# Two-layer hybrid attention trunk on eight cores: where layer 1's first projections and a sequence's second slab's projections stand in the instruction order

## The edit

First part. The eight `xout` of layer 1's slab 0, its two `absorb` and its rotary tables move from the last slab's gate products to those of the slab before; their load starts one slab earlier and has seven staging buffers in place of three. Between the last slab's gate products come, two tiles at a time, layer 1's first projections (c_q, c_kv, k_rope, the four banded key tiles), with the latent sums and row. The gates of that slab take two PSUM banks of their own. The last slab's sums of squares over chunks 4 to 7 come after, behind the first latent gate tile. A part of the clearing of attention buffers on POOL moves earlier; four weight loads move by seven places.

Second part. For slabs 1 and 5 of each layer, the first list of `project_steps` now goes on to the first query tile. So values, rotary keys, latent norm, keys, latent transposes and latent query products stand beside the banded part of the attention of slab 0 or 4, and no longer after it.

```diff
+        late = [(0.4, 0.0, [("fsum", 0, NG - 1, c) for c in range(4, 8)] + [("fstat", 0, NG - 1)])]
+        one += z(T_GB) + late + norm + z(T_GB + 1) + krt[0] + krt[1] + z(T_GB + 2) + ltr + lq[0] + z(T_GB + 3) + lq[1] + lq[2]
...
+    elif n == 0:
+        two = va[0] + lq[3] + lr[0] + q[0] + q[1] + lr[1] + tables + va[1] + q[2] + va[2] + q[3] + va[3] + g[0] + g[1] + g[2] + g[3]
...
     steps, cut = one + two, len(one)
+    if n % NSL == 1:
+        cut = min(i for i, s in enumerate(steps) if s[2] and s[2][0][:4] == ("z", l, n, T_QA))
...
+def first_projections():
+
+    def z(tile):
+        return [("z", 1, 0, tile, 0), ("z", 1, 0, tile, 1)]
+
+    return [z(T_CQ), z(T_CQ + 1), z(T_CKV), z(T_KR) + [("lsum", 1, 0)], z(T_KA),
+            z(T_KA + 1) + [("lrow", 1, 0)], z(T_KA + 2), z(T_KA + 3)]
...
+        if l == 0 and n == NG - 2:
+            put(i, ("xout", 1, 0, c))
+            if c in (2, 4):
+                put(i, ("absorb", 1, c // 2 - 1))
+            if c == 5:
+                put(i, ("tables", 1, 0))
         if l == 0 and n == NG - 1:
-            put(i, ("xout", 1, 0, c))
+            put(i, *first_projections()[c])
...
-                    put(i + 6 + 2 * k, ("w1", 4 * n - 10 + k))
+                    put(i + (6 if n == 4 else 13) + 2 * k, ("w1", 4 * n - 10 + k))
...
-            steps += [("pads",), ("xload", 1, 1)]
+            steps += [("xpow", 1, 1), ("pads", 1), ("xload", 1, 1)]
...
+            if s[:3] == ("gate", 0, NG - 1):
+                take(s, 4, LAST_BANKS)
```

More of the change, by code:

```diff
@@ L38 @@
 WIDE_BANKS = (2, 3, 0, 1)
+LAST_BANKS = (2, 3)
 EMB_BANKS = (4, 5)
@@ L399, in project_steps @@
     absorb = [(0.25, 0.0, [("absorb", l, kc)]) for kc in range(2)]
-    one = absorb + [(0.0, 0.0, [("tables", l, 0)])] if l > 0 and n == 0 else []
+    one = []
     start = l == 0 and n == 0
@@ L415, in project_steps @@
     else:
-        one += z(T_CQ) + z(T_CQ + 1) + z(T_GB) + z(T_CKV) + va[0] + z(T_GB + 1) + sums + z(T_KR) + row + z(T_GB + 2) + va[1] + z(T_GB + 3)
+        late = [(0.4, 0.0, [("fsum", 0, NG - 1, c) for c in range(4, 8)] + [("fstat", 0, NG - 1)])]
+        one += z(T_GB) + late + norm + z(T_GB + 1) + krt[0] + krt[1] + z(T_GB + 2) + ltr + lq[0] + z(T_GB + 3) + lq[1] + lq[2]
     if start:
@@ L419, in project_steps @@
         two += k[3] + lr[0] + q[0] + q[1] + lr[1] + q[2] + q[3] + g[0] + g[1] + g[2] + g[3]
+    elif n == 0:
+        two = va[0] + lq[3] + lr[0] + q[0] + q[1] + lr[1] + tables + va[1] + q[2] + va[2] + q[3] + va[3] + g[0] + g[1] + g[2] + g[3]
     else:
-        two = (va[0] + krt[0] + va[1] + krt[1] if n > 0 else krt[0] + krt[1]) + norm + va[2] + va[3]
+        two = va[0] + krt[0] + va[1] + krt[1] + norm + va[2] + va[3]
         two += k[0] + ltr + k[1] + lq[0] + lq[1] + k[2] + lq[2] + lq[3] + k[3] + lr[0] + q[0] + q[1] + lr[1] + tables + q[2] + q[3]
@@ L430, in project_steps @@
             squares, sums, row, out = (end - 56, end - 46), (end - 50, end - 40), end - 36, (end - 26, end - 10)
+        if l == 1 and n == 0:
+            out = end - 24, end - 10
         put = {out[c // 4] + c % 4: (0.0, 0.0, ("xout", l, n + 1, c)) for c in range(8)}
@@ L437, in project_steps @@
         else:
-            more = {end - 46: ("xpow", l, n + 1), end - 43: ("xrow", l, n + 1)}
+            more = {6: ("xrow", l, 1)} if n == 0 else {end - 46: ("xpow", l, n + 1), end - 43: ("xrow", l, n + 1)}
         for i, s in more.items():
@@ L485, in wide_steps @@
         put(i + 1, ("emit", l, n, c))
-        put(i + 4, ("fsum", l, n, c))
+        if (l, n) != (0, NG - 1) or c < 4:
+            put(i + 4, ("fsum", l, n, c))
         if l == 0 and n + 4 < NG and c % 2 == 1:
             put(i + 10, ("hload", l, n + 4, c // 2))
-        if l == 0 and n == NG - 2:
+        if l == 0 and n == NG - 3:
             if c == 0:
@@ L497, in wide_steps @@
             put(i, ("bias", 1, 1))
+        if l == 0 and n == NG - 2:
[4 more added lines that the diff above has]
+                put(i, ("tables", 1, 0))
         if l == 0 and n == NG - 1:
-            put(i, ("xout", 1, 0, c))
+            put(i, *first_projections()[c])
         if c == 7:
-            put(i + 4, ("fstat", l, n))
+            if (l, n) != (0, NG - 1):
+                put(i + 4, ("fstat", l, n))
             if n + 2 < NG:
                 put(i + 2, ("emb", l, n + 2))
+            if l == 0 and n == NG - 2:
+                put(i + 3, ("pads", 0))
             if l == 0 and n in (4, 5):
                 for k in range(4):
-                    put(i + 6 + 2 * k, ("w1", 4 * n - 10 + k))
+                    put(i + (6 if n == 4 else 13) + 2 * k, ("w1", 4 * n - 10 + k))
             if n < 2:
@@ L561, in banks @@
     table = {}
-    turn = [0, 0, 0, 0]
+    turn = [0, 0, 0, 0, 0]
     wide = False
@@ L587, in banks @@
                 wide = True
-            if wide:
+            if s[:3] == ("gate", 0, NG - 1):
+                take(s, 4, LAST_BANKS)
+            elif wide:
                 take(s, 1, WIDE_BANKS)
@@ L761, in xstage @@
             if l == 1 and n == 0:
-                return MXf[:, 1024 + c % 3 * 1024:2048 + c % 3 * 1024].bitcast(F32)
+                return scf(c - 3) if 3 <= c < 7 else MXf[:, 1024 + c % 7 * 1024:2048 + c % 7 * 1024].bitcast(F32)
             return xsf(c % 4)
@@ L769, in xstage_sem @@
                 return f"x1_{c}"
-            return f"xm{c % 3}" if l == 1 and n == 0 else f"xs{c % 4}"
+            return f"xm{c % 7}" if l == 1 and n == 0 else f"xs{c % 4}"
         def xnext(l, n, c):
@@ L775, in xnext @@
                 return c + 4 if n > 1 and c < 4 else None
-            k = 3 if n == 0 else 4
+            k = 7 if n == 0 else 4
             return c + k if c + k < 8 else None
@@ L933, in tensor_program @@
                         pe.wait_ge(*C.at("aproj", l, n, "sq", 2))
-                        m = pe.matmul(PS[bank][:, 4 + j:5 + j], ptv(5)[:, j * 128:(j + 1) * 128], ones_b[:, 0:1], True, True)
+                        sq = SQ[:, 2, :] if l > 0 else ptv(5)
+                        m = pe.matmul(PS[bank][:, 4 + j:5 + j], sq[:, j * 128:(j + 1) * 128], ones_b[:, 0:1], True, True)
                     m.then_inc(*C.up("psum", *s))
@@ L1191, in scalar_program @@
                         ac.wait_ge(*C.at("dproj", l, n, tile))
-                        ac.act(ptv(5), scf(4), AF.Square).then_inc(*C.up("aproj", l, n, "sq", 2))
+                        ac.act(SQ[:, 2, :] if l > 0 else ptv(5), scf(4), AF.Square).then_inc(*C.up("aproj", l, n, "sq", 2))
                     elif tile >= T_GB or T_GA <= tile < T_CQ:
@@ L1712, in pool_program @@
                         po.dma(wuv[:], w_uv_d[1]).then_inc(*C.landed("wuv", 1))
-                elif kind == "pads":
+                elif kind == "pads" and s[1] == 0:
+                    po.wait_ge(*C.at("awide", "fsq", 0, NG - 2, 7))
+                    for k in range(4):
+                        po.wait_ge(*C.at(f"st0_{k}", 0, NG - 2, 2 * k + 1))
+                    alone()
+                    po.fill(qav[64:128, :, 0, :], 0.0).then_inc(*C.up("gmem", "qa0", 1))
+                    before[0] = C.at("gmem", "qa0", 1)
+                    alone()
+                    po.fill(qav[0:64, :, 1, :], 0.0).then_inc(*C.up("gmem", "qa", 1))
+                    before[0] = C.at("gmem", "qa", 1)
+                elif kind == "pads" and s[1] == 1:
                     po.wait_ge(*C.at("pwide", "gate", 0, NG - 1, 7))
@@ L1721, in pool_program @@
                     po.wait_ge(*C.at("awide", "fsq", 0, NG - 1, 7))
[L1722 to L1729, removed]
                     for k in range(4):
@@ L1819, in sync_program @@
                     else:
-                        for c in range(3 if n == 0 else 4):
-                            if n == 1:
+                        for c in range(7 if n == 0 else 4):
+                            if n == 0 and c >= 3:
+                                sp.wait_ge(*C.at("pwide", "out", 0, NG - 2, 7))
+                            elif n == 1:
                                 sp.wait_ge(*C.at("pwide", "gate", 0, NG - 1, 7))
```

## The computation

```python
# BATCH 16, SEQ 2048, D_MODEL 1024, DEPTH 2; 8 banded heads of 64, 4 latent heads of 128+64
for i in range(DEPTH):
    xn = rmsnorm(h, norm_mix[i])
    z = xn @ w_in[i]          # [A q | A k | A v | A gate | B c_q | B c_kv | B k_rope | B gate], 3008 columns
    o_a = chunked_relpos_attention(q_a, k_a, v_a, rel_bias[i])    # own 64-frame chunk and the 8 before it
    o_b = mla_attention(c_q, c_kv, k_rope_raw, g_q[i], w_uq[i], g_kv[i], w_ukv[i], cos, sin)
    # inside: rmsnorm(c_q) @ w_uq, rmsnorm(c_kv) @ w_ukv, rope, block-causal mask
    mixed = concat([o_a * silu(gate_a), o_b * silu(gate_b)])
    h = h + mixed @ w_out[i]
    gate = sigmoid(rmsnorm(h, norm_ple[i]) @ w_pg[i] + b_pg[i])
    h = h + (p[i] @ w_pe[i]) * gate
return rmsnorm(h, norm_final)
```

## Where the time went without the edit

| | |
|---|---|
| time, median of 3 runs | 2024.14 us (2023.55 to 2025.42) |
| the profiled execution | 2026.05 us |
| its span, slowest core | 2024.5 us |
| PE busy | 1911.7 us (94%) |
| DVE busy | 1257.4 us (62%) |
| ACT busy | 1228.9 us (61%) |
| POOL busy | 168.8 us (8%) |
| PE's share of the chain that ended last | 81% |

### Its profile

The page is one execution under the profiler, slowest core; times in us unless marked ns, Lnnn a source line. Parts: engine busy times, 40 slices in busy tenths (PEclk is TensorE's granted clock), DMA queues, the critical chain, the costliest instruction groups (busy, mean ns, idle before and its releaser), DMA issues.

```text
span 2024.5 us, 36669 instructions; the slowest of 8 cores (2011.7 to 2024.5 us)
## 1 busy us (share of the span) xinstructions
PE 1911.7 (94%) x14267; PEld 1043.6 (52%) x14532; DVE 1257.4 (62%) x2725; ACT 1228.9 (61%) x2333; POOL 168.8 (8%) x416
## 2 busy tenths in 40 slices
PE   5889999998999999999989999999999999999996
PEld 2355565654556564444434455555445555555453
DVE  4666655456665544675767757564766755376868
ACT  2466585855658576766634475666546657676664
POOL 5000000000000000001120000000000000000000
PEclk9999999999999999999989999999999999999998
DMA  9422212121211193747742211111211208355523
GB/s 182 125 87 89 64 53 68 46 66 58 90 50 49 38 253 109 230 161 175 183 127 66 76 35 58 49 48 36 74 61 38 61 24 202 129 153 169 163 78 120
DMA packets 84790, 199.43 MB, mean 99 GB/s; under 512 B 9750, under 2 KB 26890, under 8 KB 82058
## 3 DMA queue, kind: packets, MB, share of 16 engines
q1 hardware_dynamic: 75050, 167.19, 25.5%
q0 software_dynamic: 9568, 29.89, 8.7%
HBM read 172.27 MB, written 52.03 MB: 111 GB/s over the span
## 4 chain that ended last, share of the span: by engine, by line
PE 81%; DVE 8%; ACT 5%; DMA 3%; issue 2%; POOL 1%; POOLq 0%; DVEq 0%; SPq 0%
PE psa L104 79%; ACT sb_pt L111 3%; DMA sb_w<-w_in 2%; PE psa L107 1%; DVE sb_pt L115 1%; DVE sb_sc L115 1%; ACT sb_sc L111 1%; DVE sb_mx L123 1%; DVE sb_hb L123 1%; POOL sb_rwc L115 1%; DVE sb_qa L126 1%; DVE sb_sg L123 1%; DMA sb_rb<-rows 1%; DVE sb_pt L123 0%; DVE sb_ona L115 0%
## 5 line engine op out<-in xcount | busy, mean ns | idle before, releaser
L111 ACT ACTIVATE sb_pt<-psa 128x512 bf16<-128x512 f32 (+3 forms) x1248 | 608.4, 556 | 84.9 <-PE psa L104 74.9
L104 PE MATMUL psa<-sb_hb,sb_w 128*128 128x512 bf16 x2495 | 602.8, 383 | 16.9 <-DVE sb_sg L123 5.3
L104 PEld LDWEIGHTS psa<-sb_hb,sb_w 128*128 128x128 bf16 x2560 | 243.6, 99 | 293.4 <-issue 14.8
L104 PE MATMUL psa<-sb_qb,sb_ckt 128*128 128x512 bf16 (+3 forms) x1226 | 323.2, 346 | 7.3 <-DVE sb_mx L123 2.7
L115 DVE TENSOR_TENSOR sb_pt<-sb_pt,sb_eb 128x256 bf16<-128x256 bf16 (+2 forms) x608 | 176.3, 295 | 136.7 <-ACT sb_pt L111 126.0
L104 PE MATMUL psa<-sb_w,sb_hb 128*128 128x512 bf16 x1011 | 241.8, 385 | 6.6 <-DMA sb_w<-w_in 3.9
L104 PE MATMUL psa<-sb_ckvt,sb_pt 128*128 128x129 bf16 x2176 | 224.2, 220 | 8.9 <-POOL sb_pt L132 5.0
L104 PEld LDWEIGHTS psa<-sb_ckvt,sb_pt 128*128 128x128 bf16 x2176 | 168.6, 98 | 99.8 <-POOL sb_pt L132 8.1
L104 PE MATMUL psa<-sb_qa,sb_ka 128*128 128x256 bf16 (+3 forms) x846 | 194.4, 295 | 6.1 <-DVE sb_mx L123 2.6
L104 PEld LDWEIGHTS psa<-sb_va,sb_pt 128*128 128x128 bf16 x2240 | 134.3, 98 | 93.1 <-DVE sb_pt L115 24.5
L111 ACT ACTIVATE sb_sc<-psa 128x512 f32<-128x512 f32 x161 | 96.2, 598 | 133.4 <-PE psa L104 128.4
(11 more groups left out here) (162 smaller groups left out, 2499.3 us busy)
## 6 DMA issues: line engine op xcount, KB each, us to landing
sb_xs<-x SPq DMA_DIRECT2D x72, 256.0 KB, 3.3
mixd<-sb_mx SPq DMA_DIRECT2D x128, 128.0 KB, 1.9
sb_xs<-h SPq DMA_DIRECT2D x56, 256.0 KB, 4.4
sb_w<-w_in POOLq DMA_DIRECT2D x24, 512.0 KB, 12.7
sb_rb<-rows SPq DMA_DIRECT2D x38, 256.0 KB, 3.5
sb_w<-mixd SPq DMA_DIRECT2D x8, 1024.0 KB, 8.5
sb_w<-x SPq DMA_DIRECT2D x16, 512.0 KB, 12.0
h<-sb_w SPq DMA_DIRECT2D x16, 512.0 KB, 6.1
```

What stands on the lines that cost most here:

```text
L104: return self.place(lambda h: h.matmul(out, lhsT=lhsT, rhs=rhs, start=start, stop=stop, skip_group_check=skip))
L111: return self.place(lambda h: h.activation(out=out, in_=in_, func=func, scale=scale))
```

## A guess before measuring

TensorE was taken to bound the kernel nearly everywhere (94% busy), with VectorE the bound at the layer seam. From 2024.1 us, 8.5 for the seam and 9 for four attentions came off: 2006.6, predicted 2007 us, range 1999 to 2016.

## On the chip

New time over old: 0.9891, so faster.

| | before | after |
|---|---|---|
| median of 4 runs | 2024.78 us (2023.55 to 2025.81) | 2004.03 us (2000.69 to 2006.37) |
| ratio, 95% interval | | 0.9891 (0.9879 to 0.9903) |
| span of the profiled execution, slowest core | 2024.5 us | 2002.6 us |
| mean span of the eight cores | 2017.2 us | 1995.3 us |
| PE busy, slowest core | 1911.7 us | 1896.1 us |

What follows compares the result with a forecast made beforehand.

Steps and rivals of the forecast that it cites:

- The attention term: A sequence's first attention, four times: moved values and keys fill TensorE's holes; half of about 19 us taken, 9 us.
- The seam term: Between the layers: about 11.8 us come off, 3 us are given back, net 8.5 us.
- The clock: Seam between the layers: granted clock 0.51 after the wait, so some 3 of 6.2 busy us are lost.
- all the idle time comes off: Three windows at the layer seam: TensorE's 2.5, 3.8 and 2.5 us idle, 8.8 in all, counted as gain.
- What the moved xouts cost: Gates before the last: VectorE falls 3 to 4 us behind, first c_q tile needs the last xout; 3 us given back.
- VectorE is the bound in the last gates: Layer seam: a gate chunk with an xout costs VectorE about 2.6 us; without one it waits 0.25 us for TensorE.
- The way to the other side: Moved latent norm delays attention masks, 4 us lost in each of four, seam gain eaten: 2030 us; chance of slower 0.04.
- the other part of the fear: Late weights and clearing of the value buffers behind the last store eat the gain between the layers.

Runs made afterwards that it cites:

- the seam's part alone: The changed kernel with the first list's cut for slabs 1 and 5 at its old place: 2016.92 us, ratio 0.9954 against the kernel before.

## Review

### Why the prediction was right in its direction and range, and which terms were mis-sized

The time measured, 2004.03 us, lies 3 us below the predicted 2007 and inside the range of 1999 to 2016. The sum, 8.5 us from the seam and 9 from the attentions, got both places right and both sizes wrong, in opposite directions, so part of the closeness of the total is luck.

**The main cause.** Most of the gain comes from the attentions of slabs 0 and 4, four in the two layers. There TensorE had run out of other work and waited on the exponentials, masks and divisions of a short attention; values, keys and latent products now fill the waits. With that part alone the kernel took 2010.21 us against 2026.04 (ratio 0.9919, 0.9901 to 0.9937), and the stretches that hold the four attentions shrank by 4.0, 4.2, 2.8 and 3.1 us, 14.1 in the mean of the cores, against 22 us for the whole change. The gain goes with the amount of other work that TensorE gets before the attention ends: with only the values, rotary keys and latent norm moved, it got 6.0 in place of 9.5 us more of it in one attention, and the stretches gave 7.8 in place of 14.1 us.

**The attention term was mis-sized: 9 us forecast, 14.1 measured.** The step was to take half of the idle time that the windows show, length less TensorE's busy time. For one pass on a core at full clock that was about right: idle fell from 7.49 to 5.45 us, by 2.04, where half of the 5.0 us of idle time in a 30 us window of that attention is 2.5. But the pass fell from 156.99 to 153.17 us, and the other 1.78 us came out of the busy time, with the same 1169 matmuls. The reason is in how the rows count. Timeline of TensorE on core 3 before:

```profile
466.78 0.38 PE L104 MATMUL psa<-sb_qa,sb_ka 128*128 128x512 bf16 x1
...
467.78 1.03 PE L104 MATMUL psa<-sb_hb,sb_w 128*128 128x512 bf16 x4
...
470.84 1.89 PE L104 MATMUL psa<-sb_hb,sb_w 128*128 128x512 bf16 x8
```

Eight take 1.89 us and four 1.03, so one more costs 0.215 us, while one alone is shown with 0.38. Some 0.17 us of each unbroken row is the end of its last matmul, in which the next could already have begun. A wait shorter than that counts as busy, and every longer one is shown 0.17 us too short. Counted from the start of each matmul to that of the next, less the spacing that its shape has back to back, TensorE's waits in the pass come to 15.2 us before and 11.4 after. The difference is the whole 3.8 us by which the pass is shorter, so no matmul got faster; about half of the waits had been shown as busy time. The Trainium skill, "TensorE: Matmul & The Clock Gate", section "Step-by-step: what each phase is for", says the same of the hardware: the drain of one matmul overlaps the next, and only an isolated one shows it; the trace agrees, with 0.215 us from one to the next against 0.38 for one alone. "Perfetto Trace Analysis" of the Trainium skill (section "Identifying the Most-Contended Engine") warns that matmul busy time is a poor measure of how close TensorE is to its limit; here it hid 1.78 of 3.82 us.

**A term was left out: the low clock after the attentions.** The sum had the clock at the seam only. Windows of core 2 before, the end of an attention and what follows it:

```profile
480.00:490.00 10.00, 6.61 (x72) 4.12 (x73) 7.32 (x28) 6.20 (x17) 1.64 (x7) 1.00 0.11 39
490.00:500.00 10.00, 9.69 (x43) 4.43 (x45) 5.11 (x8) 2.43 (x5) 0.24 (x1) 0.83 0.11 37
```

TensorE was busy for 6.61 of 10 us, with no single wait over 0.7 us, and then the granted clock of the next 10 us was 0.83, part of it at 1.2 in place of 2.4 GHz, which takes 1.7 us from a stretch that is nearly all matmuls. Two, five and four of the eight cores had such a fall at the three later attentions, six cores in all; after the change no core had one. In layer 0's second pass the two cores with a fall gained 5.2 and 5.5 us, the six without it 3.8. In layer 1's second pass the four with a fall gained 4.1, 4.1, 4.1 and 3.9, the four without it 2.4. The fall is worth 1.4 to 1.7 us where it happens; in the mean of the cores that is 0.4, 1.0 and 0.8 us at the three, some 2.2 of the 14.1 us (an estimate from these numbers).

**The seam term was mis-sized the other way: 8.5 us forecast, 6.9 measured.** With the seam's part alone the kernel took 2016.92 us (ratio 0.9954, 0.9938 to 0.9970), and the seam stretch went from 276.5 to 269.6 us. The sum let all the idle time of the seam's windows come off, 8.8 us, and 3 us of low clock with it, and gave 3 us back for the moved xouts.

The clock was sized right. Before, TensorE was busy for 5.4 us of the low clock at the seam in the mean of the cores, of which half, 2.7 us, is lost; with the seam's part alone one core of eight still had a fall there, and after the whole change none.

The step that failed is that all the idle time comes off. From the end of slab 6's gates to the first scores of layer 1, TensorE's idle time fell from 9.7 to 4.1 us in the mean of the cores, by 5.6. The wait for the last squares went from 4.8 to 0.3 us, but VectorE's latent norm and the next slab's xouts now stand in the same ten microseconds as the gate and query tiles. TensorE waits 1.7 us for the gate tile, where it had waited 1.1, and 1.1 us for the query tile, which is new.

What the moved xouts cost was over-sized, and that made up for part of it. The gates of slabs 5 and 6 took 69.74 us where they had taken 66.02, but TensorE had 444 matmuls there in place of 424. The 20 are work that was moved, 2.3 us at their usual spacing. Its idle time went from 0.00 to 0.98 us, and its waits from start to start by 1.5 us, against the 3 that were given back. The first c_q tile waited 0.3 us for its xout. In the mean of the cores, 5.6 us of idle time and some 2.5 of low clock came off, and some 1.3 us of waits came back, about 1.1 of them in these gates.

**"VectorE is the bound in the last gates" agrees with the runs, but it is not the whole of the seam.** With the xouts and the last sums of squares gone from the last gates and the projections left behind them, the kernel took 2020.83 us, and the seam stretch still gained 4.0 of the 6.9 us. These gates took 16.6 us on the cores without a late row, and 20.4 to 23.5 before. How much of that is due to the xouts and how much to the squares is not shown. The projections between the gates bring the other 2.9, by covering VectorE's rotary and key copies (1.3 and 0.7 us of waits in the version without them) and, on some cores, a gate row that lands late (1.9 us). How the 2.9 us divide between these was read from waits and not tried by itself.

**The way to the other side did not come.** It was feared that the moved latent norm would wait on VectorE for its row and hold up the masks of the attention, up to 2030 us in all. No wait of that kind shows on TensorE. The waits of one attention, 440 to 500 us on core 3, before and after:

```profile
PE psa L104 <- DVE sb_mx L123: 1.3, 3, 0.4
PE psa L104 <- DVE sb_ona L115: 1.0, 2, 0.7
PE psa L104 <- ACT sb_pt L111: 0.5, 2, 0.4
PE psa L104 <- POOL sb_rwc L115: 0.5, 1, 0.5
PE psa L107 <- DVE sb_ona L115: 0.5, 1, 0.5
```

```profile
PE psa L105 <- DVE sb_mx L124: 1.1, 2, 0.7
PE psa L105 <- ACT sb_pt L112: 0.5, 2, 0.4
PE psa L105 <- POOL sb_rwc L116: 0.5, 1, 0.5
PE psa L105 <- DVE sb_ona L116: 0.3, 1, 0.3
```

The waits of this attention for its divided sums (sb_ona) go from 1.5 us to 0.3, and no new kind appears. Late weights and the clearing of the value buffers, the other part of the fear, are in none of the waits of TensorE at the seam on this core.

### What to carry to other kernels

Where short matmuls alternate with waits on other engines, don't size a gain by the idle column alone: compare a whole stretch with the time that its matmuls take back to back, since about 0.17 us of each wait is counted as busy. Independent matmuls of a following stage are worth most beside the stage whose chain of small steps is the limit; look there for a low granted clock as well. When an engine's block of work is moved ahead, list what then stands together on that engine at both places, for the move is paid for in the first and can make a new wait in the second. And when a stretch gets longer, count its instructions before calling that a loss: here 2.3 of 3.7 us were work that had moved in.

### What the runs showed of the hardware that was not expected

- In the second pass of layer 0 the same kernel's cores differ only by the falls of the granted clock. The cores with no fall agreed within 0.03 us before (156.99 to 157.02 us), and the two with one took 158.42 and 158.68.
- After the change all eight cores took 153.15 to 153.20 us for that pass. Filling the waits also took the spread away.
